# Reordering VectorE and ScalarE work around the down products of a Hymba-style layer

## What was changed

It changes where each engine does some of its work. One more unit per FFN (the gate unit behind the four spread units of part 1) has its weight blocks added by transfer. In part 3, TensorE's third to eighth down products and the first projections wait for `x_added` (the add and the multiplication) and no longer for `x_summed` (the add). For q = 0 of part 3 one more tile of the second product goes ahead of the last tile of the first. ScalarE does `silu_0` at the end of a gate unit and no longer after the next unit's `seed_p1`. On VectorE, `d_split_lo`, and for q = 3 the weight sums and the first low weights, stand ahead of everything else in a whole unit; the conversions `x_to_std` of a unit's two tiles stand ahead of its adds and no longer in the unit before; and the reciprocal of `make_std` moves from the plain products into the first unit.

```diff
@@ -182,10 +182,7 @@
 
 def sum_by_transfer(s, v):
 
-    if not (strassen(s, v) and strassen(s, v - 1) and strassen(s, v - 2)):
-        return False
-    kind, f = PLAN[s][v][0:2]
-    return kind == "spread" or FIRST[1] + AHEAD < f < FIRST[3] + AHEAD and PLAN[s][v - 1][0] == "gate"
+    return strassen(s, v) and strassen(s, v - 1) and strassen(s, v - 2) and not (PLAN[s][v][0] == "gate" and not FIRST[1] + AHEAD < PLAN[s][v][1] < FIRST[3] + AHEAD)
 
 
 def transfer_sums(s, v):
@@ -952,8 +949,6 @@
                         pe.wait_ge(x_added, x_updates(s, 1))
                     else:
                         pe.wait_ge(evacuated, STAGES[s]["ea"] + 2 * PLAIN[s])
-                elif p == 3:
-                    pe.wait_ge(x_summed, KD * s + d - 1)
                 else:
                     pe.wait_ge(x_added, x_updates(s, p) + d - 1)
             whi_t, wlo_t = d_hi(s, v), d_of(wlo7, s, v)
@@ -981,9 +976,9 @@
                         p4(s, v - 1)
                         if unit[1] == 3:
                             down(s, v, 0, list(range(3, t - 1)))
-                            down(s, v, 1, list(range(t - 2)))
+                            down(s, v, 1, list(range(t - 1)))
                             down(s, v, 0, [t - 1])
-                            down(s, v, 1, [t - 2, t - 1])
+                            down(s, v, 1, [t - 1])
                             continue
                         down(s, v, 0, list(range(3, t)))
                     else:
@@ -1013,7 +1008,7 @@
                 if before[name]:
                     pe.wait_ge(evacuated, before[name])
                 else:
-                    pe.wait_ge(x_summed, KD - 1 + pair_of[name])
+                    pe.wait_ge(x_added, x_updates(0, 3) + 7 + pair_of[name])
             q = name[0] == "q"
             n = NH_OUT if q else NH_ALL
             product(U_IN + m, pair[pair_of[name]], KD, columns(xhi, xlo, META if q else 0, n), n, wait_k, ks)
@@ -1465,11 +1460,8 @@
                 u_before, more = strassen(s, v - 1), v + 1 < len(PLAN[s])
                 if u_before:
                     keep_u4(s, v - 1)
-                gate_before = u_before and PLAN[s][v - 1][0] == "gate"
                 if kind == "whole":
                     q = unit[2]
-                    if gate_before:
-                        silu_0(s, v - 1)
                     if q < 3:
                         d_split_hi(s, v + 1)
                     elif more:
@@ -1494,7 +1484,7 @@
                     hi_b(s, v + 1)
                 else:
                     d_split_hi(s, v + 1)
-                if gate_before:
+                if u_before and PLAN[s][v - 1][0] == "gate":
                     silu_1(s, v - 1)
                 keep_u2(s, v)
                 if v == 0:
@@ -1505,6 +1495,8 @@
                 if strassen(s, v + 1):
                     hi_c(s, v + 1)
                 tiles_hi(s, v)
+                if kind == "gate":
+                    silu_0(s, v)
 
         def end_down(s, d):
 
@@ -2023,8 +2015,12 @@
         def whole_step(s, v):
 
             _, p, q = PLAN[s][v]
+            if q < 3:
+                d_split_lo(s, v + 1)
+            elif v + 1 < len(PLAN[s]):
+                weight_sums(s, v + 1)
+                weight_lo(s, v + 1, 0)
             if q == 0:
-                d_split_lo(s, v + 1)
                 take_chain(s, v - 1)
                 if p == 0:
                     x_to_std(s, 0)
@@ -2033,20 +2029,13 @@
                 make_hid(s, v - 1)
                 if p == 3:
                     tile_lo(s, KF - 1)
-            elif q == 3 and v + 1 < len(PLAN[s]):
-                weight_sums(s, v + 1)
-            elif q < 3 and p == 0:
-                d_split_lo(s, v + 1)
+            elif p == 0:
+                x_to_std(s, 2 * q)
+                x_to_std(s, 2 * q + 1)
             add_down(s, p, 2 * q)
-            if 0 < q < 3 and p == 3:
-                d_split_lo(s, v + 1)
             if s == 0 and p == 3:
                 next_tile(2 * q)
-            if q < 3 and p == 0:
-                x_to_std(s, 2 * q + 2)
-                x_to_std(s, 2 * q + 3)
             if q == 3 and v + 1 < len(PLAN[s]):
-                weight_lo(s, v + 1, 0)
                 weight_lo(s, v + 1, 1)
             if s and p == 3 and q == 3:
                 last_down()
@@ -2076,6 +2065,7 @@
                     weight_lo(s, v + 1, 0)
                     weight_lo(s, v + 1, 1)
                 if v == 0:
+                    make_std(s)
                     t4_lo(s, STAGES[s]["n"])
                 if u_before:
                     take_up0(s, v - 1)
@@ -2153,7 +2143,6 @@
         t_lo(0, 3, n)
         weight_lo(0, 0, 2)
         plain_gate(0, 3, pair[0])
-        make_std(0)
         plain_hid(0, 3, pair[1])
         tile_lo(0, 3)
         units(0)
@@ -2403,7 +2392,6 @@
         weight_lo(1, 0, 2)
         dve.wait_ge(rstd_ready, 3)
         plain_gate(1, 0, outpair[0])
-        make_std(1)
         plain_hid(1, 0, outpair[1])
         tile_lo(1, 0)
         units(1)
```

## What the kernel has to compute

```python
D_MODEL, D_FF = 1024, 2816
def _half_ffn(x, norm_g, w_gate, w_up, w_down):
    h = _rmsnorm(x, norm_g)
    return x + 0.5 * ((jax.nn.silu(h @ w_gate) * (h @ w_up)) @ w_down)
...
xp = _half_ffn(xp, ffn1_norm[l], ffn1_w_gate[l], ffn1_w_up[l], ffn1_w_down[l])
u, q, k, v = _project(_rmsnorm(xp, mix_norm[l]), pos_p, w_in[l], q_norm[l], k_norm[l])
...
xp = xp + mixed @ w_out[l]
xp = _half_ffn(xp, ffn2_norm[l], ffn2_w_gate[l], ffn2_w_up[l], ffn2_w_down[l])
```

## Baseline

| | |
|---|---|
| median time | 866.88 us (865.76 to 867.32) |
| the profiled execution's own time | 867.32 us |
| its span | 865.5 us, 17146 instructions |
| TensorE busy | 855.6 us (99%) |
| VectorE busy | 705.3 us (81%) |
| ScalarE busy | 443.7 us (51%) |
| TensorE waiting for the low down weights (L1826) | 2.1 us, once |
| TensorE waiting for the u2 copies of ScalarE (L1392) | 1.3 us in two waits (0.4 at 107 us, 1.0 at 607 us) |
| chain that ended last | TensorE 90%, VectorE 4%, DMA 3% |
| pace of matmuls in a row of the chain | 12 in 1.49 us |

### One profiled run, no edit

One profiled execution on the slowest core, in us unless ns is written; L12 is line 12 of the kernel. 1 busy time (PEld: TensorE's weight loads), 2 busy tenths in 40 slices (PEclk: granted clock), 3 DMA queues, 4 the chain that ended last, 5 costly groups with the idle time before them and its releaser, 6 DMA issues.

```text
span 865.5 us, 17146 instructions
## 1 busy us (share of the span) xinstructions
PE 855.6 (99%) x6943; PEld 840.8 (97%) x6943; DVE 705.3 (81%) x1059; ACT 443.7 (51%) x702; POOL 73.5 (8%) x71
## 2 busy tenths in 40 slices
PE   9999999999999999999999999999999999999998
PEld 8999999999999999999889999999999999999988
DVE  7996899889987986845886799967998899889843
ACT  8642365546554553444754566532755465545510
POOL 0000011101110000013332000000111111100000
PEclk9999999999999999999999999999999999999999
DMA  8231576667656422422402405315766776664321
GB/s 297 77 111 49 188 191 149 165 174 200 179 129 172 151 92 94 143 80 83 131 27 63 158 26 171 121 31 203 176 169 150 195 207 165 137 193 140 106 74 62
DMA packets 59263, 117.46 MB, mean 136 GB/s; under 512 B 5136, under 2 KB 20624, under 8 KB 59184
## 3 DMA queue, kind: packets, MB, share of 16 engines
q1 hardware_dynamic: 48208, 98.16, 34.9%
q0 software_dynamic: 9248, 15.73, 12.1%
q10 hardware_dynamic: 1728, 2.48, 0.8%
HBM read 112.41 MB, written 3.60 MB: 134 GB/s over the span
## 4 chain that ended last, share of the span: by engine, by line
PE 90%; DVE 4%; DMA 3%; issue 1%; ACT 1%; SPq 1%; DVEq 0%; ACTq 0%
PE ps L882 19%; PE ps L884 19%; PE ps L883 19%; PE ps L761 17%; PE ps L966 11%; DVE wlo L1819 1%; DMA full<-gu 1%; PE ps L1142 1%; PE ps L1124 1%; DMA o_y<-ybuf 1%; PE ps L1133 1%; DVE full L1804 1%; DMA xT<-x 1%; PE ps L1097 0%; DVE sqx L2120 0%
## 5 line engine op out<-in xcount | busy, mean ns | idle before, releaser
L882 PE MATMUL ps<-xhi,whi 128*128 128x260 f32 (+1 forms) x1092 | 310.7, 285 | 2.4 <-ACT u2c L1392 1.3
L884 PE MATMUL ps<-xhi,wlo 128*128 128x260 f32 (+1 forms) x1092 | 310.1, 284 | 0.0
L883 PE MATMUL ps<-xlo,whi 128*128 128x260 f32 (+1 forms) x1092 | 309.7, 284 | 0.0
L1819 DVE TENSOR_TENSOR wlo<-full,whi 128x1024 fp32r<-128x1024 f32 (+1 forms) x165 | 210.5, 1303 | 0.0
L882 PEld LDWEIGHTS ps<-xhi,whi 128*128 128x128 f32 x1092 | 205.4, 188 | 4.0 <-issue 3.3
L884 PEld LDWEIGHTS ps<-xhi,wlo 128*128 128x128 f32 x1092 | 205.5, 188 | 0.0
L883 PEld LDWEIGHTS ps<-xlo,whi 128*128 128x128 f32 x1092 | 205.5, 188 | 0.0
L1369 ACT CAST whi<-full 128x1536 fp32r<-128x1536 f32 (+1 forms) x55 | 76.4, 1390 | 37.8 <-PE ps L884 37.7
L883 PE MATMUL ps<-hlo,whi 128*128 128x268 f32 (+1 forms) x336 | 95.7, 285 | 0.0
L884 PE MATMUL ps<-hhi,wlo 128*128 128x268 f32 (+1 forms) x336 | 95.4, 284 | 0.0
L882 PE MATMUL ps<-hhi,whi 128*128 128x268 f32 (+1 forms) x336 | 95.4, 284 | 0.0
(11 more groups left out here) (220 smaller groups left out, 1457.7 us busy)
## 6 DMA issues: line engine op xcount, KB each, us to landing
full<-gu SPq DMA_DIRECT2D x78, 512.0 KB, 4.5
full<-d SPq DMA_DIRECT2D x32, 384.0 KB, 3.7
full<-gu SPq DMA_DIRECT2D x39, 256.0 KB, 3.5
full<-gu POOLq DMA_DIRECT2D x18, 512.0 KB, 5.9
full<-d POOLq DMA_DIRECT2D x16, 384.0 KB, 5.3
full<-d SPq DMA_DIRECT2D x8, 768.0 KB, 4.2
raw<-w_in SPq DMA_DIRECT2D x10, 512.0 KB, 3.8
raw<-gu SPq DMA_DIRECT2D x8, 512.0 KB, 3.9
```

The source lines that it names most:

```text
L882: nc.tensor.matmul(dst, whi_t, mhi_t, start=(first and pr == 0), stop=False, skip_group_check=True)
L883: nc.tensor.matmul(dst, whi_t, mlo_t, start=False, stop=False, skip_group_check=True)
L884: last = nc.tensor.matmul(dst, wlo_t, mhi_t, start=False, stop=(pr == pairs - 1), skip_group_check=True)
L1819: nc.vector.tensor_tensor(wlo7[:, v % 3, b, 0:w], full[:, v % 3, b, 0:w], whi7[:, v % 2, b, 0:w].bitcast(F32), ALU.subtract).then_inc(lo_r ...
```

## On the chip

The kernel now needs 1.2% more time.

The changed kernel takes 875.71 us (875.05 to 878.2, 5 runs) where the kernel before takes 865.76 us (864.59 to 867.32, 5 runs): 9.95 us more, a ratio of 1.0117 (95% interval 1.0099 to 1.0136). The forecast was 868.2 us.

The account below looks back on a forecast made before the run. The prediction took TensorE to bound the kernel, computing in nearly all of the span. Its terms, -3.2 + 1.7 + 0.6 + 2.6 - 0.2, summed to +1.5 us; it named 868.2 us, likely between 865.4 and 871.0.

Parts of the forecast that it names:

- the step on the moves called harmless: Transfer-added weight blocks for one more unit, the reciprocal's new place and the earlier silu act where TensorE hardly waits: -0.2 us.
- The wait for the add and the multiplication: Last parts, third down product: TensorE idle for about 0.85 us in each feed-forward, +1.7 us.
- A loop in the first feed-forward's last part: VectorE's 1.75 us split before the adds, looping through ScalarE, takes about 9.7 us for two products of 8.8: +0.6 us.
- The conversions at the end of part 0: Two conversions of x behind VectorE's weight sums move the next unit by +1.3 us in each feed-forward, +2.6 us.
- The gain in the last part: Before the last part's fifth down product: most of a 2.1 us wait and 1.3 us of slow matmuls goes, -3.2 us.
- The extra unit whose weight blocks a transfer adds: One more unit's weight blocks added by transfer, where TensorE hardly waits; part of a joint -0.2 us.
- The alternative that the forecast gave for a slower end: One or two new waits also lower the clock: about 871 us; chance of slower by over 0.2%: 0.40.

## Review

### Why the prediction was wrong

The forecast was +1.5 us, in the range from 865.4 to 871.0 us, and the kernel took 875.71 us, +9.95 us. (+1.5 us on the 866.88 us known then makes 868.4 us, not the 868.2 us that was named; it changes nothing here.) Below, a unit is seven block products P1 to P7 of TensorE, and ScalarE's u4 copy reads out a PSUM bank before TensorE's P3 adds into it.

**The main cause was the step on the moves called harmless.** The forecast put the reciprocal's new place, the earlier silu and one more unit added by transfer together at -0.2 us, since they "act where TensorE hardly waits". Of these the first two, made alone in the kernel before, cost 7.9 us: 873.28 us beside 865.39 us. The reciprocal keeps VectorE for 3.49 us in the first Strassen unit, ahead of the evacuation of P2. ScalarE now does the silu of that evacuation ahead of its u4 copy, and so the copy, which does not need that evacuation, waits for it too. TensorE needs the copy for P3 and idles for 2.2 us in each feed-forward. In the profile of the kernel with these two moves alone the granted clock was 0.50 for a while behind both waits, which cost another 1.7 and 2.0 us. It takes both moves: with the reciprocal alone moved the kernel took 867.75 us (+2.4), the changed kernel with only the reciprocal put back took 870.03 us (5.7 less), and with only the silu put back 872.29 us, where in both no wait for the u4 copy was left. That TensorE did not wait there before was read rightly; how much slack it had there was not computed. The durations were at hand: a reciprocal of 3.4 us, against 3 us of P1 and P7 between P5 and P3.

**The wait for the add and the multiplication: right.** TensorE's third down product of the last part was to wait 0.85 us for them in each feed-forward, since the two first products now end close together. The trace after shows 0.98 and 0.97 us. A loop in the first feed-forward's last part, where VectorE's split of the low weights now stands ahead of the adds and ScalarE's work behind it, was put at +0.6 us and shows 0.37 us. The changed kernel with the reciprocal put back and TensorE's waits and order of tiles in part 3 as before took 867.61 us, 2.4 us less than with the reciprocal alone put back (2.1 us by the ratios to the kernel before, which took 0.9 us less beside the later runs).

**The conversions at the end of part 0: right in kind, and near in size.** Two conversions of x now stand ahead of VectorE's last adds of part 0, and were put at +2.6 us in two places. In the changed kernel's profile less is to be seen: new waits for the add of product 6 of 0.64 and 0.7 us, waits for the u2 copies of 0.7 and 0.9 us where there were 0.4 and 1.0, and a wait of 0.4 us for low weights gone, +1.1 us in all. With only the reciprocal put back the waits for that add are 0.6 and 1.3 us, and putting VectorE's order around the down products of parts 0 and 3 back as well took 3.0 us off the time (2.4 us by the ratios), of which the loop above is 0.4: 2.0 to 2.6 us, near the 2.6 us of the forecast. VectorE's order there, from the trace of the changed kernel:

```profile
99.55 1.22 DVE L1796 TENSOR_TENSOR full<-full 128x1024 f32<-128x1024 f32 x1
...
102.14 1.22 DVE L1811 TENSOR_TENSOR wlo<-full,whi 128x1024 fp32r<-128x1024 f32 x1
103.27 1.34 DVE L1902 TENSOR_TENSOR xT<-xT,std 128x536 f32<-128x536 f32 x2
104.53 0.71 DVE L1981 SCALAR_TENSOR_TENSOR xT<-ps,xT 128x536 f32<-128x536 f32 x1
```

The sums, the split and the conversions (1.34 us) all stand ahead of the add at 104.53 us, and TensorE starts the next unit only at 105.38 us, after 0.64 us of waiting.

**The gain in the last part: the step that was counted too surely.** It was -3.2 us: 2.1 us of TensorE's waiting for the low down weights, which VectorE split only behind an add that waited for an output transfer, and the slow matmuls behind that wait. In the changed kernel's trace both are gone. But the 2.1 us came from one profiled execution, of 867.32 us, the longest of the five first times of the kernel before. In the kernel with the reciprocal and the silu alone moved the same wait was 1.4 us, with the reciprocal alone 1.7 us, and the granted clock stayed at 1.00 behind it in both. With VectorE's order around the down products and the reciprocal put back, in the otherwise changed kernel, the wait did not return at all and the time fell from 870.03 to 867.07 us. So in that kernel VectorE's new order cost 2.4 to 3.0 us and gained nothing to be seen: by the times in its trace, TensorE's own new delay of 0.97 us, and an output transfer that landed sooner (6.2 us after the first multiplication began, and not 8.1 us), already covered the wait. What the new order gains beside TensorE's old waits was not separated.

**The extra unit whose weight blocks a transfer adds** was part of the -0.2 us. No run isolates it. In the changed kernel VectorE waits 2.4 us in two places for transfers of gate and up weights between 640 and 800 us, where before it had no such wait, and TensorE's two waits for `upn` are 0.5 us as they were. So the gain that was forecast can't be seen.

The alternative that the forecast gave for a slower end, about 871 us by a lower clock behind the new waits of parts 0 and 3, was not what happened either. In the profiles no window behind those waits had a lower clock, and the median of the changed kernel does not need one at all. Three of its five executions, the median of 875.71 us among them, had a mean granted clock of 1.000, the value of the profiles without any slow stretch, and took 875.05 to 875.71 us; the other two, at 0.998, took 877.03 and 878.2 us. A mean clock of 0.998 goes with about 2 us more in the kernel before, too: of sixteen executions measured beside the first runs, ten at 0.999 or 1.000 have a median of 864.8 us and six at 0.998 one of 867.0 us.

Open: the single parts do not add up exactly. 7.9 us for the two moves alone and 4.6 us for the rest alone make 12.5 us, and the whole is 9.95 us. Part of this is the clock: the two moves alone had, by their mean clocks, two slow stretches in three of four executions, the changed kernel none or one. In the two profiles compared, TensorE is not busy for 16.2 us of the span after and 9.9 us before, and its busy time is 1.8 us longer, 8.1 us in all. The rest of the 9.95 us is that the profile before is of an execution 1.6 us above its median and the one after of an execution 0.4 us below.

### What to carry to other kernels

When an instruction is moved within an engine's order, write down what the instructions behind it now wait for through it: an evacuation that needed only its own data can inherit the wait of the one put ahead of it, and two moves on two engines can close a chain to the bottleneck that neither closes by itself. An engine without idle time tells that the old order had slack, not how much; measure the distance from the release to the need before calling a move of 3.5 us free. A wait seen once in one profile, next to a transfer, is a sample and not a constant.

### What the runs showed of the hardware

The cost of a short idle stretch of TensorE was nearly doubled by the clock, but not each time. In the changed kernel two waits of TensorE for the same copy, of 2.18 us in the first feed-forward and 2.16 us in the second, were followed by clocks of 0.51 and 1.00. The rows give the length, the busy times of TensorE, its weight loads, VectorE, ScalarE and GpSimd, the clock, the DMA share and GB/s:

```profile
69.00:71.00 2.00, 2.00 (x10) 2.00 (x11) 2.00 (x3) 1.09 (x2) 0.00 (x0) 0.51 0.00 0
...
545.00:547.00 2.00, 1.82 (x15) 1.82 (x16) 1.84 (x2) 0.40 (x2) 0.00 (x0) 1.00 0.00 1
```

With the reciprocal and the silu alone moved in the kernel before, both waits were followed by the low clock:

```profile
70.00:72.00 2.00, 2.00 (x11) 2.00 (x11) 2.00 (x2) 0.73 (x1) 0.00 (x0) 0.50 0.00 0
545.00:547.00 2.00, 2.00 (x12) 2.00 (x11) 1.93 (x3) 0.85 (x1) 0.00 (x0) 0.50 0.00 0
```

Waits of up to 1.7 us in these traces were not followed by a lower clock in the windows that were looked at. A slow stretch did not need a wait, however: in two of the profiles (the reciprocal alone moved; and the changed kernel with the reciprocal and VectorE's order around the down products put back) the granted clock was 0.50 from 422 to 424 us, in the mixing part, where TensorE was busy for at least 1.98 us of every 2 us from 410 us on and no wait of it is listed from 395 to 425 us. So a low clock alone does not show that a wait caused it. Nor does a mean clock of 0.998 tell where in the execution it fell. The Trainium skill, "TensorE: Matmul & The Clock Gate", section "What's actually happening", says that the gate has only two settings, half and full. These windows agree: 0.50 and 0.51 inside the slow stretches and 1.00 outside. The values between in longer windows (0.89 over 15 us and 0.86 over 12 us in the kernel with the two moves) are of windows that hold some of both.

The reciprocal took 3444 ns on average where a multiplication of tiles of the same size took 701 ns. The Trainium skill, "VectorE: DVE Perf Modes", section "First, the fixed hardware budget", says that the reciprocal is an iterative divide; the ratio of 4.9 measured here agrees with an instruction that is no single pass.
